# The RWKV-7 recurrence of a hybrid decoder layer: 128x128 head blocks against compact 64x64 blocks in four quadrants of the array

**Trace summary.** The page is one execution under the profiler, slowest core; times in us unless marked ns, Lnnn a source line. Parts: engine busy times, 40 slices in busy tenths (PEclk is TensorE's granted clock), DMA queues, the critical chain, the costliest instruction groups (busy, mean ns, idle before and its releaser), DMA issues.

```text
span 1422.0 us, 16995 instructions
## 1 busy us (share of the span) xinstructions
PE 1344.4 (95%) x6800; PEld 709.4 (50%) x6800; DVE 431.4 (30%) x1009; ACT 179.4 (13%) x411; POOL 13.3 (1%) x13
## 2 busy tenths in 40 slices
PE   6999999899999999999999999988999899999897
PEld 3568888699978544343343333432434334434332
DVE  3422453683235232221221212221122212213122
ACT  0002333414310010000000000000000000000000
POOL 0100000000000000000000000000000000000000
PEclk9998999999999999999999999999999999999999
DMA  7442232130017799999999999999999999999997
GB/s 309 162 163 90 69 117 111 60 118 1 1 75 318 311 393 407 426 427 427 428 426 428 427 427 428 427 428 428 427 428 428 428 428 427 427 427 428 428 427 301
DMA packets 33633, 456.36 MB, mean 321 GB/s; under 512 B 4126, under 2 KB 4510, under 8 KB 6078
## 3 DMA queue, kind: packets, MB, share of 16 engines
q1 hardware_dynamic: 33598, 455.87, 76.8%
HBM read 454.80 MB, written 1.05 MB: 321 GB/s over the span
## 4 chain that ended last, share of the span: by engine, by line
PE 75%; DMA 22%; DVE 2%; issue 1%; ACT 0%; SPq 0%; POOL 0%; DVEq 0%; POOLq 0%
PE banks L1306 71%; DMA arena<-experts 21%; PE banks L1309 4%; DVE arena L1017 1%; DMA arena<-weights 1%; DMA arena<-x 0%; DVE arena L732 0%; DVE arena L821 0%; SPq L478 0%; DVE arena L628 0%; ACT arena L1160 0%; DVE arena L609 0%; ACT arena L1171 0%; DVE arena L823 0%; ACT arena L1196 0%
## 5 line engine op out<-in xcount | busy, mean ns | idle before, releaser
L1306 PE MATMUL banks<-arena 128*64 128x512 f32 (+11 forms) x6152 | 1269.8, 484 | 59.8 <-DMA arena<-experts 39.4
L1306 PEld LDWEIGHTS banks<-arena 128*64 128x64 f32 (+4 forms) x6152 | 641.2, 163 | 623.9 <-issue 589.0
L1088 DVE COPY arena<-banks 128x512 f32<-128x512 f32 x32 | 22.1, 692 | 367.6 <-PE banks L1306 367.6
L1309 PEld LDWEIGHTS banks<-arena 128*128 128x128 f32 (+3 forms) x648 | 70.5, 140 | 83.6 <-issue 80.3
L1309 PE MATMUL banks<-arena 128*128 128x128 f32 (+3 forms) x648 | 96.6, 280 | 13.5 <-DVE arena L622 10.0
L1054 DVE TENSOR_TENSOR arena<-banks,arena 128x512 f32<-128x512 f32 x64 | 44.1, 689 | 209.3 <-PE banks L1309 209.3
L1283 ACT ACTIVATE arena<-arena 128x256 f32<-128x256 f32 x64 | 26.7, 416 | 572.3 <-DVE arena L1058 572.3
L1281 ACT COPY arena<-banks 128x512 f32<-128x512 f32 x64 | 37.5, 585 | 267.4 <-PE banks L1306 267.4
L1017 DVE TENSOR_TENSOR arena<-banks,arena 128x512 f32<-128x512 f32 x32 | 22.1, 692 | 96.1 <-PE banks L1306 96.1
L1062 DVE SCALAR_TENSOR_TENSOR arena<-arena 128x256 f32<-128x256 f32 x64 | 27.3, 426 | 17.9 <-ACT arena L1283 17.9
L1160 ACT ACTIVATE arena<-arena 128x256 f32<-128x256 f32 (+2 forms) x56 | 22.9, 411 | 40.8 <-DVE arena L754 40.8
(11 more groups left out here) (168 smaller groups left out, 291.9 us busy)
## 6 DMA issues: line engine op xcount, KB each, us to landing
arena<-experts SPq DMA_DIRECT2D x192, 2048.0 KB, 24.5
arena<-weights SPq DMA_DIRECT2D x22, 2048.0 KB, 7.8
arena<-const SPq DMA_DIRECT2D x1, 1166.5 KB, 11.3
arena<-x SPq DMA_DIRECT2D x2, 512.0 KB, 3.9
arena<-mem SPq DMA_DIRECT2D x1, 1024.0 KB, 13.4
arena<-x SPq DMA_DIRECT2D x1, 1024.0 KB, 17.3
out<-arena SPq DMA_DIRECT2D x2, 512.0 KB, 2.9
arena<-up SPq DMA_DIRECT2D x2, 256.0 KB, 17.4
```

The source lines that it names most:

```text
L1088: eng.tensor_copy(osb, psum[:, 7, :]).then_inc(s["bank7_out"], 1)
L1306: return pe.matmul(o, lhsT, rhs, start=start, stop=stop, skip_group_check=True)
L1309: return pe.transpose(o, in_, ident[0:in_.shape[0], 0:in_.shape[0]])
```

**Timings so far.**

- time, median of 3: 1428.06 us (1424.24 to 1431.78)
- profiled execution, its own time: 1423.79 us
- its span in the trace: 1422.0 us
- TensorE busy: 1344.4 us (95%), 6800 matmul instructions
- VectorE busy: 431.4 us (30%)
- ScalarE busy: 179.4 us (13%)
- mean granted clock of TensorE: 0.978 of full speed
- memory traffic over the span: 321 GB/s

**Task.**

```python
def rwkv7_mixer(p, shift_mix, w0, w_up, a0, a_up, g_up, k_k, k_a, r_k, ln_w, ln_b):
    ...
    w = -jax.nn.softplus(-(w0 + jnp.tanh(xw) @ w_up)) - 0.5
    a = jax.nn.sigmoid(a0 + xa @ a_up)
    g = jax.nn.sigmoid(xg) @ g_up
    ...
    kk = kk / jnp.maximum(jnp.linalg.norm(kk, axis=-1, keepdims=True), 1e-12)
    k = k * (1.0 + (a - 1.0) * k_a)
    decay = jnp.exp(-jnp.exp(heads(w)))

    def step(state, inp):
        r_t, w_t, k_t, v_t, a_t, b_t = inp
        sa = jnp.einsum('bhvk,bhk->bhv', state, a_t)
        state = (state * w_t[:, :, None, :] + sa[..., None] * b_t[:, :, None, :]
                 + v_t[..., None] * k_t[:, :, None, :])
        return state, jnp.einsum('bhvk,bhk->bhv', state, r_t)

    seqs = tuple(jnp.moveaxis(t, 1, 0) for t in (r4, decay, k4, v4, -kk, kk * a4))
    _, y = lax.scan(step, jnp.zeros((B, H, N, N), jnp.float32), seqs)
    ...
    y = ((y - mu) * lax.rsqrt(var + GN_EPS)).reshape(B, S, H * N) * ln_w + ln_b
    bonus = jnp.sum(r4 * k4 * r_k, axis=-1, keepdims=True) * v4
    y = (y + bonus.reshape(B, S, H * N)) * g
```

**Change tried.** The heads stay on the channels where the projection left them, so that a head has lanes 0 to 63 or 64 to 127. Each product is made for one head and one chunk at a time, as a 64x64 block, with its row half and its column half of the array given by head parity (hh), chunk half (e) and c = hh xor e; four neighbouring instructions visit four quadrants. A product of the first kind thus has 32 matmuls of 64 columns in place of 16 of 128. Transposes of 64x64 blocks are now plain matmuls with the identity. X and the transpose of M share a job. The scaled vectors a, b, k, r are each one operation on 128 lanes in place of eight on 64. The decays are summed as exponents by the scan, and ScalarE takes the exponentials of the sum and of its negative, in place of a product scan and a reciprocal. One of the merges that stood behind the sum of squares (ksum) is dealt out, three matmuls at a time, inside the levels. The mean and variance of the heads are formed between the matmuls of branch 0, and ln_w and ln_b are folded into the gate and the bonus beforehand.

```diff
-MERGE_CUTS = {"attention": 5, "ksum": 5, "state": 1, "Y": 1}
+MERGE_CUTS = {"attention": 5, "ksum": 4, "levels": 1, "state": 1, "Y": 1}
...
-            do(eng.tensor_tensor_scan(Dc.rearrange("p a b -> p (a b)"), dE.rearrange("p a b -> p (a b)"), pat, 0.0,
-                                      ALU.mult, ALU.add))
+            do(eng.tensor_tensor_scan(sums.rearrange("p a b -> p (a b)"), pat, dE.rearrange("p a b -> p (a b)"), 0.0,
+                                      ALU.mult, ALU.add), s["sums_done"])
...
-            for hh in range(2):
-                lanes = slice(DH * hh, DH * hh + DH)
-
-                def ch(ap):
-                    return ap.rearrange("p (j c) n -> p j c n", j=4)[lanes]
-
-                for j in range(4):
-                    o = {w: til[w][:, 2 * j + hh, :].rearrange("p (c n) -> p c n", n=CH) for w in "abkr"}
-
-                    def at(ap):
-                        return ap[lanes, j, :].rearrange("p (c n) -> p c n", n=CH)
-
-                    do(stt(o["a"], at(kkn), -1.0, ch(dprev)[:, j], ALU.mult, ALU.mult), s["tilde_done"])
-                    do(tt(o["b"], at(aa), at(Di), ALU.mult), s["tilde_done"])
-                    do(tt(o["k"], at(k_), at(Di), ALU.mult), s["tilde_done"])
-                    do(tt(o["r"], at(r_), ch(dnow)[:, j], ALU.mult), s["tilde_done"])
-                do(cp(DC.rearrange("p (j two) c -> p two j c", two=2)[:, hh],
-                      ch(Dc)[:, :, :, CH:CH + 1].rearrange("p j c n -> p j (c n)")))
+            eng.wait_ge(s["D_ready"], 2)
+            do(tt(til["k"], k_, Di, ALU.mult), s["tilde_done"])
+            do(tt(chunks(til["r"]), chunks(r_), dnow, ALU.mult), s["tilde_done"])
+            do(cp(DC.rearrange("p j c -> p (j c)"), Dc[:, :, CH]))
+            taken(eng, ("ksum", 1))
+            do(ts(norm, norm, 1e-12, None, ALU.max))
+            settle()
+            do(eng.reciprocal(norm, norm))
+            settle()
+            do(tt(kkn, kkn, norm, ALU.mult))
+            settle()
+            do(stt(chunks(til["a"]), chunks(kkn), -1.0, dprev, ALU.mult, ALU.mult), s["tilde_done"])
+            do(tt(aa, aa, kkn, ALU.mult))
+            settle()
+            do(tt(til["b"], aa, Di, ALU.mult), s["tilde_done"])
+            do(cp(T1, bc(bc(C("eye"), 1, 8), 1, 2)))
...
-            for b in range(4):
-                full(("A", b))
-                do(tt(four(Am, b), bank4(("A", b)), bc(C("low"), 1, 4), ALU.mult))
-                free(eng.copy_predicated(four(Tm, b), bc(C("lo1"), 1, 4).bitcast(U32), bank4(("A", b))), ("A", b))
-            for w, dst, mask in (("Kk", Kk, "upp"), ("Rb", Rb, "uppi"), ("Rk", Rk, "uppi")):
-                for b in range(4):
-                    full((w, b))
-                    free(tt(four(dst, b), bank4((w, b)), bc(C(mask), 1, 4), ALU.mult), (w, b))
+
+            def blocks(job, n=8):
+                return B(job)[:, 0:n * CH].rearrange("p (a n) -> p a n", a=n)
+
+            for hh in range(2):
+                full(("A1", hh))
+                free(eng.copy_predicated(T1[:, hh], bc(C("lo1"), 1, 8).bitcast(U32), blocks(("A1", hh))), ("A1", hh))
+            for hh in range(2):
+                full(("A", hh))
+                free(tt(Am[:, hh], blocks(("A", hh)), bc(C("low"), 1, 8), ALU.mult), ("A", hh))
+            o = CONST["upp"][0]
+            both = const[:, o:o + 2 * CH]
+            for hh in range(2):
+                for t in range(TT):
+                    full(("KR", hh, t))
+                    free(tt(KR[:, hh, 4 * t:4 * t + 4].rearrange("p a w n -> p a (w n)"),
+                            B(("KR", hh, t)).rearrange("p (a n) -> p a n", a=4), bc(both, 1, 4), ALU.mult),
+                         ("KR", hh, t))
+            for hh in range(2):
+                full(("Rb", hh))
+                free(tt(Rb[:, hh], blocks(("Rb", hh)), bc(C("uppi"), 1, 8), ALU.mult), ("Rb", hh))
...
             for n in LEVELS:
-                for b in range(4):
-                    full(("MX", n, b))
-                    free(eng.copy_predicated(four(Mm, b), bc(C(f"up{n}"), 1, 4).bitcast(U32), bank4(("MX", n, b))),
-                         ("MX", n, b))
-            for b in range(4):
-                t, hq = divmod(b, 2)
-                full(("rhat", b))
-                r3 = til["r"][:, 4 * hq:4 * hq + 4, t * P:(t + 1) * P]
-                free(tt(r3, r3, B(("rhat", b), DH).rearrange("p (h n) -> p h n", h=4), ALU.add), ("rhat", b))
-
-            taken(eng, ("Q", 0))
+                for t in range(TT):
+                    for e in range(2):
+                        full(("MX", n, t, e))
+                        free(eng.copy_predicated(Mm[:, e, 4 * t:4 * t + 4], bc(C(f"up{n}"), 1, 4).bitcast(U32),
+                                                 blocks(("MX", n, t, e), 4)), ("MX", n, t, e))
...
-            do(tt(yb, yb, bc(V("ln_w"), 2, S), ALU.mult))
-            settle()
-            do(tt(yb, yb, bc(V("ln_b"), 2, S), ALU.add))
-            settle()
-            do(tt(yb, yb, bon, ALU.add))
-            settle()
-            do(tt(obT, yb, gg, ALU.mult), s["ob_done"])
-            settle()
-
-
-            for n in BRANCHES:
+            do(tt(yb, yb, gg, ALU.mult))
+            settle()
+            do(tt(obT, yb, bon, ALU.add), s["ob_done"])
...
-            do(act_(tmp, tmp, ACT.Copy, scale=-EM05 / 2, bias=-EM05 / 2))
-            settle()
-            do(act_(dE[:, :, 1:CH + 1], tmp.rearrange("p j (c n) -> p (j c) n", n=CH), ACT.Exp), s["decay_done"])
+            do(act_(dE[:, :, 1:CH + 1], tmp.rearrange("p j (c n) -> p (j c) n", n=CH), ACT.Copy, scale=-EM05 / 2,
+                    bias=-EM05 / 2), s["decay_done"])
...
+            eng.wait_ge(s["sums_done"], 1)
+            do(act_(Di.rearrange("p j (c n) -> p (j c) n", n=CH), sums[:, :, 1:CH + 1], ACT.Exp, scale=-1.0), s["D_ready"])
+            do(act_(Dc, sums, ACT.Exp), s["D_ready"])
...
+            def turn_at(o, in_, rows):
+                return mm(o, in_, ident[rows, rows])
...
+            HALF = (slice(0, CH), slice(CH, P))
+            QUADS = [(hh, e, hh ^ e) for e in range(2) for hh in range(2)]
+
+            def at(lanes, job, col, n=CH):
+
+                return psum[HALF[lanes], BANK[job][0], col:col + n]
...
-            for w, left, right in (("A", "a", "b"), ("Kk", "k", "a"), ("Rb", "b", "r"),
-                                   ("Rk", "k", "r")):
-                for b in range(4):
-                    t, hq = divmod(b, 2)
-                    use((w, b))
-                    for h in range(4):
-                        tok_ = slice(t * P, (t + 1) * P)
-                        last = mm(B((w, b))[:, h * P:(h + 1) * P], til[left][:, 4 * hq + h, tok_],
-                                  til[right][:, 4 * hq + h, tok_])
-                    fill(last, (w, b))
...
+            pe.wait_ge(s["tilde_done"], 3)
+            pairs(("ta", 0), ("ta", 1))
+            for t in range(TT):
+                for j in range(4):
+                    last = {}
+                    for hh, e, c in QUADS:
+                        last[hh] = turn_at(at(c, ("ta", hh), (4 * t + j) * CH), til["a"][HALF[hh], j, chunk(t, e)],
+                                           HALF[hh])
...
+            for w, left, right in (("A1", "a", "b"), ("A", "a", "b"), ("KR", "k", None), ("Rb", "b", "r")):
+                if w != "KR":
+                    pairs((w, 0), (w, 1))
+                for t in range(TT):
+                    if w == "KR":
+                        pairs((w, 0, t), (w, 1, t))
+                    for j in range(4):
+                        last = {}
+                        for hh, e, c in QUADS:
+                            l_ = til[left][HALF[hh], j, chunk(t, e)]
+                            if w == "KR":
+                                last[hh] = mm(at(e, (w, hh, t), j * P, P).rearrange("p (w n) -> p w n", w=2), l_,
+                                              til4[HALF[hh], 0:2, j, chunk(t, e)])
+                            else:
+                                last[hh] = mm(at(c if w == "A" else e, (w, hh), (4 * t + j) * CH), l_,
+                                              til[right][HALF[hh], j, chunk(t, e)])
+                    if w == "KR":
+                        filled_both((last[0], last[1]), ((w, 0, t), (w, 1, t)))
+                if w != "KR":
+                    filled_both((last[0], last[1]), ((w, 0), (w, 1)))
...
+            def by_chunk_half(w, product):
+
+                pairs((w, 0), (w, 1))
+                last = {}
+                for t in range(TT):
+                    for j in range(4):
+                        for hh, e, c in QUADS:
+                            last[e] = product(hh, e, c, t, j, 4 * t + j)
+                filled_both((last[0], last[1]), ((w, 0), (w, 1)))
+
+            taken(pe, ("A1", 1))
+            by_chunk_half("M1", lambda hh, e, c, t, j, b: turn_at(at(c, ("M1", e), b * CH), T1[HALF[e], hh, b, :], HALF[e]))
+            taken(pe, ("KR", 1, 1))
+            taken(pe, ("vtok", 1))
```

(148 more changed lines are left out.)

362 lines of the change are left out of this document (162 added, 200 removed).

**Outcome.** New time over old: 0.9725, so faster.

The changed kernel took 1387.85 us (median of 4 runs, 1386.28 to 1388.82) against 1426.15 us for the kernel before, measured beside it. The ratio is 0.9725, with a 95% interval of 0.9692 to 0.9759: 38 us less. The profiled execution has a span of 1386.2 us against 1422.0 us.

What follows compares the result with a forecast made beforehand. TensorE was taken to set the pace until the experts stream. Its recurrence falls from 91 to 60 us, 31 us less; 5 us come back, 1.83 us and about 1 us more are saved: 1399 us, range 1370 to 1437 us.

Steps and rivals of the forecast that it cites:

- TensorE bounds the kernel there: Until the experts stream, TensorE sets the pace in the recurrence; time taken from its stream comes off the end nearly in full.
- the recurrence before at 91 us: TensorE's recurrence before: products 64 us, batches of transposes 9 us, token transposes 4 us, 120 narrow matmuls 14 us.
- the prices: Recurrence before: 14.29 us for 128 instructions of 128 columns, 58 ns for each narrow instruction.
- the compact form in series at 118 us: Recurrence after, its instructions one after another at the prices of before: 109 + 7 + 2 = 118 us.
- the way to the other side: Recurrence: quadrants don't overlap, doubled matmuls run in series, kernel ends 25 us later at 1453 us; slower by over 0.5%: 0.17.
- its price of 58 ns: Narrow matmuls of the recurrence before: 41 instructions in 2.37 us, said to have all used one quadrant.
- The mis-sized term: Recurrence after: alternating quadrants give about twice the rate, issue of four instructions per matmul holding it below four: 60 us.
- The other mis-sized term: Levels: shorter products expose round trips to ScalarE and VectorE, partly covered by the merge's interleaved matmuls: 5 us back.
- the merge inside the levels covers part of the waits: Levels: interleaved merge matmuls cover part of the exposed round trips; moving the merge there costs nothing in sum.
- 3 us from the end of the recurrence: Shorter end, and mean and variance inside the first branch, save the 1.83 us wait ahead of the last branch and about 1 us more.
- the 65 us: Recurrence after: 60 us of work with quadrants alternating, and 5 us of exposed round trips.

**Why the prediction was right, and where its terms were off.**

The main cause of the gain is the order of the quadrants: matmuls of 64x64 that fall into different quadrants of the array run side by side. With the same matmuls issued one quadrant after another in long runs, the stretch from the first token transpose to the loads released by Y took 126.3 us, against 83.7 us in the changed kernel, and the kernel took 1442.6 us against 1426.1 us for the kernel before it. So the whole gain of 38 us hangs on the order of the quadrants. The compact blocks and the shorter vector chain by themselves are no gain: the blocks double the count of matmuls while halving the columns of each, and in series the kernel came out 1.2% slower by the median (ratio 1.0104 to 1.0140). Four of its five executions had a lower mean clock than the fifth, for a reason that no trace shows; that fifth, the profiled one, had a span 0.4% above that of the kernel before.

- The prediction held that TensorE bounds the kernel there and that time saved comes off the end. It does: Y released its loads 37.5 us earlier and the span fell by 35.8 us.
- It put the recurrence before at 91 us of TensorE's time. The trace, with the merges and the sums for mean and variance taken off, shows 96.0 us. The count of matmuls was right and the prices were low: in the rows by form the 576 instructions of 128 columns have 68.9 us and were put at 64 us, and the 240 narrow ones have 19.4 us and were put at 14 us (the rows overlap at their seams, so the two differences add up to more than 5 us).
- It put the compact form in series at 118 us and called that the way to the other side, 25 us later than before. The kernel with one quadrant at a time in long runs bears out the direction. With its 24 us of merges taken off the 126.3 us, its recurrence took about 102 us against 96 us before, and the kernel was 17 us slower than before by the median, 5 us by the spans of the two profiled executions (1427.1 and 1422.0 us). The 118 us were an overestimate, since the narrow instructions were priced at 58 ns each and took 53 ns or less.
- It said that the 41 narrow instructions behind its price of 58 ns all used one quadrant. By the loops of the kernel before they use two, one after the other: the end of PT for chunk 1 in rows 64 to 127, then Q for chunk 2 in rows 0 to 63. The price holds for runs as long as these (16 and 32 instructions), and the argument doesn't change.
- The mis-sized term is the rate. The prediction assumed that alternating quadrants give about twice the rate, because four instructions a matmul would hold it there. In the turning of a, 64 instructions took 3.41 us in one quadrant at a time, 1.91 us with two in turn and 1.16 us with four: 53, 30 and 18 ns each, a factor of 3 from one to four. A level shows nearly as much: 198 instructions in 11.23 us with one quadrant at a time and in 4.82 us with four in turn, six wide ones of the merge included in both. The reason given for a factor of two, that the issue of instructions holds the rate down, had something in it, but the hold shows as stops between blocks of the program and not in the rate within them.
- The other mis-sized term is the waits. It allowed 5 us for round trips to ScalarE and VectorE. The changed kernel waits 14.6 us there, of which 10.6 us are put down to no engine at all. They stop the stream at multiples of some 125 matmul instructions, with as many weight loads between them, and each of these nine stops ends 1.2 to 1.6 us after the instruction queue has brought a block of 16 KB: the engine waits for its own program. So the two errors worked against each other: 60 us of work and 5 us of waits were forecast, 44.7 us and 14.6 us were measured.
- Therefore four quadrants in turn are not faster than two here: blocks start no closer than 3.3 us, which is an estimated 26 ns for each of 125 instructions. With two in turn the kernel took 1382.9 us (column halves) and 1384.7 us (row halves), against 1387.9 us with four, and their intervals overlap.
- It said that the merge inside the levels covers part of the waits. With the merge moved ahead of them a level fell by 0.6 us for 1.4 us of merge taken out, so by these traces more than half of it was covered.
- It expected 3 us from the end of the recurrence: the wait of 1.83 us ahead of the last branch did go, but the sums for the mean moved behind the point where Y is done, and nothing of the 3 us is seen in the span.

The forecast of 1399 us was 11 us too high: the recurrence before was 5 us dearer than counted (96 against 91 us) and the recurrence after 6 us cheaper (59 against 65 us), so that 37 us were won up to Y and not 26 us. It is luck that the two errors behind the 65 us, the rate and the waits, cancelled in good part. Against the 11 us stand the 3 us at the end, which did not come, and 2 us by which the kernel before was quicker beside the changed one (1426.15 us) than in the times the forecast started from (1428.06 us).

The Trainium skill bears on two of these points. "TensorE: Matmul & The Clock Gate", Part 3: Packing small matmuls — row/col tiling, says that matmuls in disjoint tiles of the array run concurrently; the factor of 3 from one quadrant to four agrees. By the same section weight loads overlap with running matmuls only where the row groups differ; the order that keeps one row half and alternates columns was as quick as the other (1.91 us each for 64 instructions), so the measurement decides against that as a limit here. "Advanced Engine Details and Errata", ISA Cache, gives the cache of the instruction stream lines of 16 KB, 256 instructions each; the blocks of 16 KB and the stops after 124 to 127 pairs of a matmul and a weight load agree.

**What to carry to other kernels.**

Cutting a product into 64x64 blocks pays by the order alone: let neighbouring instructions fall into different quadrants, and measure the same instructions in series before crediting the smaller blocks. Two quadrants in turn, at 30 ns an instruction, were enough here, since the supply of instructions allowed about one each 26 ns; where that sets the pace, ask for fewer instructions rather than faster ones. A wait for which the profile names no engine is worth holding against the times of the instruction queue. When TensorE's stream is that dense, look at when large loads are issued: one that lands in it can hold up the program itself.

**What the runs showed of the hardware.**

- With runs of 16 instructions in a quadrant the cost was 53 ns each, with runs of 8 in the levels 40 ns, so one quadrant handing over to the next seems to overlap too. The kernel with runs of 8 took 1407.2 us, between the two others, and so was no clean measure of a serial order.
- A weight load of 2 MB at 345 to 352 us, at up to 434 GB/s, went with a stop of 4.03 us of TensorE's stream, late in which the granted clock went to its lower level (0.50, that is 1.2 GHz), until about 360 us; 125 narrow instructions took 3.82 us there against 1.99 us for 121 before the stop. With that load issued later the stop was 1.56 us and the clock stayed at 1.00 in that place. The long stop is not needed for the fall: with column halves alternating, the clock was at 0.50 from 349 to 357 us though no stop beside the load was longer than 0.90 us, and in the changed kernel it averaged 0.83 from 310 to 320 us with no load beside it. The stretch up to Y was 4 us shorter; in the whole time the intervals overlap (0.9669 to 0.9732 and 0.9692 to 0.9759).
- Stops of TensorE put down to "issue" were waits for its own program. In the changed kernel (9 stops), with the branch load held back (10) and with the merge moved ahead as well (11), each of the 30 ends 1.2 to 1.6 us after a block of the instruction queue. The 2 MB load delayed such a block: two blocks started 8.0 us apart beside it, and 5.5 us with the load held back.
- That this supply also makes two and four quadrants equal is argued from the spacing of the blocks (3.3 us at the least) and the equal time. No run changed the number of instructions alone, so it isn't shown beyond that. Nor is it known why four of five executions of the kernel in long runs had a lower mean clock than the fifth.
